# A weight stream in transfers of one tile in place of two

## The edit

Each of the 158 tiles gets a transfer of its own, 4 KB a partition. The wait for a ring slot is for one tile, the two transfers of a pair of slots raise the same semaphore (16 each), and TensorE waits for 32 on it, so it still starts on a pair when both tiles have landed. In DRAM each tile is now contiguous, where two tiles were interleaved by partition. The other loads keep their tile numbers, and so they stand one tile earlier in the queue: the first half of the keys (512 KB) was issued behind tiles 148 and 149 and is now between them.

```diff
-            for g in range(0, G_END, 2):
+            for g in range(0, G_END):
 
                 if g >= R:
-                    sp.wait_ge(tiles_done, g - R + 2)
+                    sp.wait_ge(tiles_done, g - R + 1)
                 at = g % R
-                sp.dma_start(ring[:, at:at + 2, :].rearrange("p a n -> p (a n)"), stream_in[g // 2]).then_inc(slot_full[at // 2], 16)
+                sp.dma_start(ring[:, at, :], stream_in[g]).then_inc(slot_full[at // 2], 16)
...
             def tile(g):
-                pe.wait_ge(slot_full[g % R // 2], 16 * (g // R + 1))
+                pe.wait_ge(slot_full[g % R // 2], 32 * (g // R + 1))
                 return ring[:, g % R, :]
...
     assert stream.shape[0] == G_END
-    stream = stream.reshape(-1, 2, P, D).transpose(0, 2, 1, 3).reshape(-1, P, 2 * D)
```

## The computation

```python
def reference(x, ...):
    x = first_block(x, ...)    # gated delta rule + HGRN2 mixers, w_out, MLP 1024->4096->1024, gate
    return second_block(x, ...)

# second_block:
    proj = hn @ w_in[l]                       # two convolution mixers
    h = h + y @ w_out[l]
    hn = rms_norm_2(h, norm_ffn_g[l])
    h = h + peer_layer(hn, peer_w_q[l], peer_sub_keys[l], peer_u[l], peer_v[l])

# peer_layer: 8 heads, 16 experts each of 16384, chosen by top-k of two key scores
    q = xf @ w_q
    idx, gates = peer_route(q, sub_keys)
    u_sel = jnp.take(u, idx, axis=0)
    act = jax.nn.gelu(jnp.einsum("chkd,cd->chk", u_sel, xc))
    v_sel = jnp.take(v, idx, axis=0)
    return jnp.einsum("chk,chkd->cd", act * gates, v_sel)
```

## Baseline

| what | value |
| --- | --- |
| time, median of 3 runs | 422.27 us (421.86 to 423.27) |
| the profiled execution: time, span of its slowest core | 423.13 us, 421.3 us |
| spans of the 8 cores | 412.6 to 421.3 us |
| PE busy | 343.6 us (82%) |
| DVE, POOL, ACT busy | 149.4, 91.0, 71.3 us |
| bytes moved by DMA | 122.17 MB, mean 290 GB/s |
| stream transfers | 79 of 1024 KB, median 28.1 us from issue to landing |
| largest parts of the chain that ended last | PE 22%, DMA 17% (nearly all the stream), issue 12%, POOL 12% |
| SyncE's waits for ring slots in the stream's loop | 122.5 us behind the matmuls of L373, in 41 waits |

### One profiled run, no edit

How to read it: one execution, slowest core, us unless ns; L and a number is a source line. 1 busy time by engine, 2 the same in 40 slices (tenths; PEclk the granted TensorE clock), 3 DMA queues, 4 the chain that set the end, 5 groups by cost and what they waited for, 6 DMA issues and landing times.

```text
span 421.3 us, 5291 instructions; the slowest of 8 cores (412.6 to 421.3 us)
## 1 busy us (share of the span) xinstructions
PE 343.6 (82%) x2150; PEld 149.0 (35%) x2152; DVE 149.4 (35%) x365; ACT 71.3 (17%) x133; POOL 91.0 (22%) x102
## 2 busy tenths in 40 slices
PE   6899998999989986999996797895816866466694
PEld 2668754555555432333332233442200100011111
DVE  0211287222284422111102227434389987300001
ACT  3103374024461101000001111322120000000000
POOL 1000004510000001000000000103465565566430
PEclk9799999999999996999998999979975555555579
DMA  8999999999823848999999999999699999999991
GB/s 210 324 335 303 245 336 330 344 331 329 301 101 113 282 131 274 286 319 345 332 347 331 342 341 331 328 337 281 260 260 316 315 312 320 310 310 328 297 321 42
DMA packets 22649, 122.17 MB, mean 290 GB/s; under 512 B 2656, under 2 KB 3168, under 8 KB 12384
## 3 DMA queue, kind: packets, MB, share of 16 engines
q1 hardware_dynamic: 13120, 88.07, 64.5%
q0 software_dynamic: 9216, 33.56, 25.6%
q10 hardware_dynamic: 288, 0.20, 0.1%
HBM read 121.56 MB, written 0.13 MB: 289 GB/s over the span
## 4 chain that ended last, share of the span: by engine, by line
PE 22%; DMA 17%; issue 12%; POOL 12%; DVE 4%; POOLq 0%; SPq 0%; ACT 0%; DVEq 0%
DMA ring<-in_stream 17%; PE psum L373 16%; POOL ring L1147 11%; PE psum L368 1%; PE psum L389 1%; PE psum L748 0%; SPq L334 0%; DVE ring L1564 0%; PE psum L380 0%; PE psum L646 0%; PE psum L583 0%; PE psum L670 0%; PE psum L669 0%; PE psum L397 0%; POOLq L1147 0%
## 5 line engine op out<-in xcount | busy, mean ns | idle before, releaser
L380 PE MATMUL psum<-ring,arena 128*32 128x256 f32 x448 | 45.6, 509 | 25.8 <-DMA ring<-in_v,arena 16.5
L373 PE MATMUL psum<-ring,xT 128*64 128x512 f32 x256 | 60.9, 626 | 1.6 <-DMA ring<-in_stream 0.8
L847 PE MATMUL psum<-arena 128*128 128x512 bf16 x62 | 31.4, 609 | 23.7 <-DVE ring L1564 22.8
L1564 DVE SCALAR_TENSOR_TENSOR ring<-ring,psum 128x1024 f32<-128x1024 f32 x32 | 38.5, 1220 | 7.2 <-DMA ring<-in_u,arena 6.9
L1147 POOL DMA_INDIRECT ring<-in_u,arena x32 | 32.5, 1015 | 29.0 <-issue 21.8
L373 PE MATMUL psum<-ring,arena 128*64 128x512 f32 x160 | 37.3, 597 | 0.0
L1147 POOL DMA_INDIRECT ring<-in_v,arena x32 | 32.1, 1004 | 23.5 <-issue 23.5
L380 PEld LDWEIGHTS psum<-ring,arena 128*32 128x32 f32 x448 | 11.6, 126 | 57.7 <-DMA ring<-in_v,arena 39.8
L368 PE MATMUL psum<-zeros 128*128 128x512 bf16 x94 | 31.0, 461 | 1.0 <-DVE zeros L1165 1.0
L373 PEld LDWEIGHTS psum<-ring,xT 128*64 128x64 f32 x256 | 18.2, 143 | 37.4 <-issue 34.2
L450 PE MATMUL psum<-ring,arena 128*128 128x512 f32 x64 | 30.0, 604 | 0.0
(11 more groups left out here) (320 smaller groups left out, 348.8 us busy)
## 6 DMA issues: line engine op xcount, KB each, us to landing
ring<-in_stream SPq DMA_DIRECT2D x79, 1024.0 KB, 28.1
consts<-in_consts SPq DMA_DIRECT2D x1, 1177.5 KB, 16.8
arena<-in_x SPq DMA_DIRECT2D x2, 512.0 KB, 5.5
arena<-in_keys SPq DMA_DIRECT2D x2, 512.0 KB, 33.8
rows<-in_rows SPq DMA_DIRECT2D x2, 384.0 KB, 31.7
ring<-in_u,arena POOLq DMA_INDIRECT x32, 10.7
ring<-in_v,arena POOLq DMA_INDIRECT x32, 11.3
h<-in_x_last SPq DMA_DIRECT2D x1, 256.0 KB, 34.0
```

Source lines behind the costliest of these rows:

```text
L373: mm = mm_(bank[b][c * L:(c + 1) * L, :], lhsT, w[:, c * HALF:(c + 1) * HALF], start=first, stop=last)
L380: mm = mm_(bank[b][rs, 0:QUART], lhsT, w[:, q * QUART:(q + 1) * QUART], start=first, stop=last)
L847: mm = mm_(psum[n % 2][:, c * HALF:(c + 1) * HALF], part_sum[:, n % PAIRS, :], xparts[:, c * HALF:(c + 1) * HALF], start=True, stop=True)
L1564: V.scalar_tensor_tensor(row, row, 1.0, psum[n % 2][:, :], ALU.mult, ALU.mult, accum_out=dots[:, n:n + 1]).then_inc(S["dot_done"], 1)
```

## Timing with the edit

Slower: a run takes 0.93% more time than it did.

The changed kernel takes 426.25 us (median of 7 runs) where the kernel before took 422.90 us beside it (7 runs). The ratio is 1.0093 with a 95% interval of 1.0068 to 1.0119: slower by 0.93%, about 3.9 us (3.4 us between the two medians). The profiled execution took 426.02 us with a span of 424.2 us on core 0. (The experiments further down ran at other times, on chips 7 and 0, where the kernel before took 420.1 and 420.5 us beside them, so they are told as ratios, and places in time are taken against each kernel's own stream. One run of 451.48 us, in which the cores of one die show a lower granted clock, is not in the ratio.)

What follows compares the result with a forecast made beforehand. The prediction took the DMA engines to bound the kernel from 158 us to 302.60 us. It summed 422.3 + 3 (packets) - 0.8 (earlier slot release) to about 424.3 us, range 420.6 to 428.0 us in 8 of 10 cases.

Steps and rivals of the forecast that it cites:

- The second half, which ends the stream, sees the same bytes ahead of it, so I add nothing: At the end of the stream: the second half of the queries has unchanged bytes ahead of it, so nothing was added.
- The keys hold up the first half by about 1.5 us: Between tiles 148 and 149: the keys delay the first half of the queries, last pair at 285.92 us, by about 1.5 us.
- +3 us for twice the packets: Stream, 158 us to 302.60 us: 4 KB packets at most about 4% dearer, 6 us in full; half taken, signals included.
- 0.8 us for a ring slot that is given back one tile earlier: At the restart near 150 us: engines start sooner by one tile's four matmuls, saving 0.8 us; later it saves nothing.
- The rival, that a shared memory rate sets the pace and the packets cost nothing: In the stream: memory rate, not packet costs, sets the pace; only the earlier release remains, 421.5 us; no separate chance given.
- SyncE's doubled issues are off the path: On SyncE, which issues the stream's transfers: twice the issues were claimed to be off the path, with no time added.

## Looking back

### Why the prediction was right in its direction and wrong in its reason

The prediction forecast 424.3 us, 2.0 us above the kernel before, with a range up to 428.0 us; measured was 426.25 us against 422.90 us, by the ratio 0.93% or 3.9 us more. It had the direction and named the place that caused the loss, but gave that place a price of zero, and reached its sum through a cost that doesn't show in the time. The cost that it had wrong is of the size of the one that it left out, and that is luck. (Its sum, 422.3 + 3 - 0.8, is 424.5 and not 424.3.)

The main cause of the measured outcome: the load of the first 512 KB of keys stood behind tiles 148 and 149, the last pair of the first half of the query weights, and now stands between them, as the issuing loop tests for its tile number after every tile and no longer after every pair. That held up the first half of the query weights, the routing of it and the first gather, by 4.2 us in the mean of the cores, and the 102 us of gathers that follow, on DMA engines that are busy for 0.99 of the time from 310 to 400 us, end that much later. With the keys alone put behind tile 149 again, and all one-tile transfers left in, the ratio to the kernel before was 1.000 (0.998 to 1.002). With two-tile transfers as before and only the keys moved ahead of that pair, it was 1.0067 (1.0037 to 1.0097).

- "The second half, which ends the stream, sees the same bytes ahead of it, so I add nothing": this step failed. Its first part held, since the stream's last pair was reached at 299.8 us in the mean of the cores (299.5 before). The conclusion didn't follow, as the gathers of the first half start before the second half is routed, and they fill the DMA engines once the stream runs dry. When they start late, the engines stand idle: from 300 to 310 us they were busy for 0.40 of the time in the mean of the cores, 0.77 before. When only the first half's scores were delayed on TensorE in the kernel before, by 2.3 us as seen at the first gather, the time rose by 2.1 us.
- "The keys hold up the first half by about 1.5 us": the mechanism was there, the size was off, 4.2 us at the first gather. Two things were missing. The 512 KB of keys cost the tile behind them more than their 1.6 us at the stream's 330 GB/s: TensorE reached the pair 3.5 us later (287.8 against 284.3 us, means of the cores). And TensorE idled 4.0 to 5.5 us for it and ran the pair's 16 matmuls at a granted clock of 0.50 on all eight cores, 1.93 us, where four cores before had 0.50 there and three had 1.00 and 1.07 us. That made the way from the pair to the scores 0.6 us longer, 4.1 against 3.5 us. With matmuls on zeros in that wait the pair took 1.07 us again on five of the eight cores, and the first gather came 1.1 us earlier against the end of the stream. The Trainium skill, "TensorE: Matmul & The Clock Gate", Part 1, has the array's clock gated to 1.2 GHz when idle and 2.4 GHz when busy; the trace agrees, with granted clocks of 0.50 and 1.00 and nearly twice the time for the same matmuls.
- "+3 us for twice the packets", less 0.8 us for a ring slot that is given back one tile earlier: mis-sized. In the run with the keys put back the two together were 0.0 us, within 0.9 us either way, in place of 2.2 us. The dearer packets are real, the stream's rate from 200 to 257 us fell by 2.3%; that is 0.45 MB, 1.4 us by my estimate at 330 GB/s. But from 158 to 200 us it rose by 2.5%, 0.33 MB or 1.0 us, for which the slots that are given back one tile earlier are the likely reason (that was not tried by itself), and the stream's last pair moved by 0.3 us only. The change also made each tile contiguous in DRAM, and no run takes this apart from the size of the packets. The Trainium skill, "DMA: Bandwidth & Descriptors", Rules for kernel authors, wants 1 MiB or more per transfer for the most bandwidth; the trace agrees to these 2.3% for 512 KB transfers in a queue that is kept full, and the end of this stream hardly moved.
- The rival, that a shared memory rate sets the pace and the packets cost nothing: the windows speak against it. The rate of the stream fell from 338.4 to 330.5 GB/s with the engines busy for 1.00 of the time in both kernels. Its outcome, no loss, is still what was measured with the keys put back.
- "SyncE's doubled issues are off the path": held; with the keys put back, 158 transfers to issue in place of 79 cost no time.

The view that doesn't show this is the chain of waits. It leads to the end of the stream, then through the second half's routing into the gathers, in the kernel before and after, because a chain names the last releaser at each step. Bytes that the DMA engines could have moved earlier and didn't are in no chain. So it didn't hold here that a wait off that chain costs nothing: TensorE's wait of 4.29 us ahead of tiles 148 and 149 is not in the changed kernel's chain. The row that showed the loss is the DMA share by window.

### What to carry to other kernels

When the grain of a loop of transfers is changed, look first at what else stands in that loop at fixed positions: a small load that slips ahead of the last tile of a group delays the whole group, here by 3.5 us for 512 KB. Where a stream is followed by other traffic that fills the same DMA engines, as the gathers do here, the start of that traffic can set the end as much as the end of the stream, and the work that starts it can be without slack even if the chain of waits runs elsewhere. Read the DMA share at the seam between two phases before and after a change; a hole there was lost for good in this kernel, as the gathers behind it ran at full rate.

### What the runs showed that was not expected

The keys' transfer seems slower than its bytes. The DMA view of the changed kernel from 262 to 300 us, in 40 slices of 0.95 us (busy tenths, then GB/s), has a dip where it passes, about 282 to 286 us:

```profile
DMA  9999999999999899999999979899999999999998
GB/s 302 328 345 302 289 332 315 241 345 341 302 349 323 293 362 358 328 259 379 358 302 276 172 168 241 315 345 362 375 354 362 345 319 323 328 276 254 392 384 332
```

276, 172, 168 and 241 GB/s against about 330 around them are some 0.4 MB that were not moved, 1.3 us. The engines count as 0.7 to 0.9 busy meanwhile, so the busy share alone hardly shows it. The kernel before has much the same dip behind its pair, at 285 to 289 us on core 4 (168, 224, 250 and 289 GB/s), so it moves with the keys. What makes the load slow, perhaps its 4 KB runs out of rows of 8 KB in DRAM, was not tried.
